# Two convolution units moved to just behind a barrier, and the last three weight tiles loaded ahead of a wait

## What was changed

CONV_LEAD = 7 takes the place of the 5 early units in the count behind the barrier. Units 5 and 6 run on TensorE, ScalarE and VectorE right behind the barrier's first small work, and TensorE and VectorE wait for the constants only after them. The 87 slots then hold 24 units, and the norm 5 as before. SyncE loads tiles 9 to 11 ahead of its wait for the sample state and of the w_o loads. Nothing that is computed changes.

```diff
--- before.py
+++ after.py
@@ -258,17 +258,17 @@
 CONV_KINDS = ("cg", "hv", "bg")
 CONV_GROUPS = [(0, 0), (0, 1), (0, 2), (1, 0), (1, 1), (1, 2), (2, 0), (3, 0), (2, 1), (2, 2), (3, 1), (3, 2)]
 CONV_STEPS = (9 + 6 + 6) * PAIRS
-CONV_EARLY = 5
-CONV_IN_WKV, CONV_IN_NORM = (3 * 29, 26 * KT), (20, (UNITS - CONV_EARLY - 26) * KT)
+CONV_EARLY, CONV_LEAD = 5, 7
+CONV_IN_WKV, CONV_IN_NORM = (3 * 29, 24 * KT), (20, (UNITS - CONV_LEAD - 24) * KT)
 
 
 def conv_first(n):
 
-    if n <= CONV_EARLY:
+    if n <= CONV_LEAD:
         return n * KT
-    n -= CONV_EARLY
+    n -= CONV_LEAD
     in_wkv, in_norm = min(n, CONV_IN_WKV[0]), min(max(n - CONV_IN_WKV[0], 0), CONV_IN_NORM[0])
-    return CONV_EARLY * KT + in_wkv * CONV_IN_WKV[1] // CONV_IN_WKV[0] + in_norm * CONV_IN_NORM[1] // CONV_IN_NORM[0]
+    return CONV_LEAD * KT + in_wkv * CONV_IN_WKV[1] // CONV_IN_WKV[0] + in_norm * CONV_IN_NORM[1] // CONV_IN_NORM[0]
 
 
 def finished_unit(n):
@@ -975,7 +975,7 @@
 
         def before_norm(chunk_step, conv_slot, slot):
 
-            n = CONV_EARLY
+            n = CONV_LEAD
             for name in PRODUCTS:
                 chunk_step(0, name, CHUNK)
                 conv_slot(n)
@@ -984,12 +984,12 @@
                 slot(0, f)
                 conv_slot(n)
                 n += 1
-            assert n == CONV_EARLY + CONV_IN_WKV[0]
+            assert n == CONV_LEAD + CONV_IN_WKV[0]
 
         HEAD_SCORED = [SCORE_SLOTS[1] + TOP_LAG + 1, SCORE_SLOTS[3] + TOP_LAG + 1]
 
         def front_to_head_0(slot, conv_slot):
-            n = CONV_EARLY + CONV_IN_WKV[0]
+            n = CONV_LEAD + CONV_IN_WKV[0]
             for f in range(NORM, HEAD_SCORED[0]):
                 slot(0, f)
                 conv_slot(n)
@@ -1081,12 +1081,12 @@
             sp.wait_ge(ops_loaded, 176)
             load_half(1)
 
+            for n in range(9, 3 * PAIRS):
+                conv_load(sp, t, d, n)
             sp.wait_ge(samp_chain, SAMP_STEPS)
             sp.wait_ge(t.samp_state_stored, 16)
             for kt in range(KT):
                 sp.dma_start(w_o[:, kt, :], d["w_o"][0, kt * P:(kt + 1) * P, :]).then_inc(const_loaded, 16)
-            for n in range(9, 3 * PAIRS):
-                conv_load(sp, t, d, n)
             for stored in t.conv_stored:
                 sp.wait_ge(stored, 16 * 4)
             load_yc(0)
@@ -1467,13 +1467,15 @@
                 pe.transpose(bank[half][0:R, 0:P], samp[:, half * R:(half + 1) * R], t.ident[:, :]).then_inc(samp_turned, 1)
             pe.sem_inc(v_used, RING)
             pe.sem_inc(sum_read, 1)
+
+            def conv_slot(n):
+                conv_products(pe, t, n)
+
+            for n in range(CONV_EARLY, CONV_LEAD):
+                conv_slot(n)
             pe.wait_ge(consts, N_CONSTS)
             pe.wait_ge(ops_loaded, 176)
             pe.wait_ge(samp_copied, 2)
-
-            def conv_slot(n):
-                conv_products(pe, t, n)
-
             before_norm(chunk_step, conv_slot, front_slot)
             front_to_head_0(front_slot, conv_slot)
             front_to_head_1(front_slot)
@@ -1902,11 +1906,13 @@
             vectors.start(dve)
             dve.tensor_scalar(alpha_eye[:, :], t.ident[:, :], ALPHA, None, ALU.mult).then_inc(eye_scaled, 1)
             front_dve.start(dve)
-            dve.wait_ge(consts, N_CONSTS)
 
             def conv_slot(n):
                 conv_vectors(dve, t, n)
 
+            for n in range(CONV_EARLY, CONV_LEAD):
+                conv_slot(n)
+            dve.wait_ge(consts, N_CONSTS)
             before_norm(chunk_step, conv_slot, front_slot)
             front_to_head_0(front_slot, conv_slot)
             assert t.conv_steps == CONV_STEPS
```

## The program it belongs to

```python
def short_conv_group(p_cv, conv_buf, conv_w):
    S = p_cv.shape[1]
    bg, cg, hv = jnp.split(p_cv, 3, axis=-1)
    z = cg * hv
    zp = jnp.concatenate([conv_buf.astype(z.dtype), z], axis=1)
    conv = sum(conv_w[j] * zp[:, j:j + S] for j in range(CONV_K))
    return bg * conv, zp[:, -(CONV_K - 1):]

def decoder_layer(h, shift_prev, conv_buf, wkv, lp):
    ...
    proj = h @ w_in
    prev_rw = shift_prev.astype(h.dtype) @ w_in[:, 3 * CONV_WIDTH:]
    y_cv, conv_new = short_conv_group(proj[..., :3 * CONV_WIDTH], conv_buf, conv_w)
    y_rw, wkv_new = rwkv7_group(proj[..., 3 * CONV_WIDTH:], prev_rw, wkv, mu, w0, w_up, a0, a_up,
                                g_up, k_k, k_a, r_k, gn_g, gn_b)
    mix = jnp.concatenate([y_cv, y_rw], axis=-1) @ w_o
    h1 = layer_norm(ALPHA * h + mix, ln1_g, ln1_b)
    h2 = layer_norm(ALPHA * h1 + peer_ffn(h1, w_q, sub_keys, peer_u, peer_v), ln2_g, ln2_b)
    return h2, h[:, -1], conv_new, wkv_new
```

## Where the time went without the edit

| what | value |
|---|---|
| median of three runs | 3496.35 us |
| profiled execution, its time | 3493.52 us |
| its span | 3491.8 us |
| TensorE busy, matmul | 3198.0 us (92%) |
| VectorE busy | 2406.0 us (69%) |
| GpSimd busy | 2115.6 us (61%) |
| stretch 300 to 350 us: TensorE busy, granted clock | 39.77 us, 0.86 |
| stretch 350 to 450 us: TensorE busy, granted clock | 100.00 us, 1.00 |
| stretch 450 to 500 us: TensorE busy, granted clock | 46.92 us, 0.97 |
| stretch 900 to 1000 us: busy share of the DMA engines | 1.03 |

### Its profile

The page is one execution under the profiler, slowest core; times in us unless marked ns, Lnnn a source line. Parts: engine busy times, 40 slices in busy tenths (PEclk is TensorE's granted clock), DMA queues, the critical chain, the costliest instruction groups (busy, mean ns, idle before and its releaser), DMA issues.

```text
span 3491.8 us, 52952 instructions
## 1 busy us (share of the span) xinstructions
PE 3198.0 (92%) x17651; PEld 1692.9 (48%) x17651; DVE 2406.0 (69%) x5831; ACT 854.4 (24%) x2031; POOL 2115.6 (61%) x2229
## 2 busy tenths in 40 slices
PE   4998998599999999999999999999999999989977
PEld 2665665454544454445444544454445454534422
DVE  5564324767767777777677767776777777877884
ACT  1322111023222322232222222322232223222221
POOL 0012910366677767766677667666776677776665
PEclk9999999899999999999999999999999999999999
DMA  4345132699999999999999999999999999999998
GB/s 156 109 115 153 49 127 74 209 355 387 409 408 394 395 408 408 395 393 408 405 390 392 408 408 394 398 409 399 394 395 408 404 399 388 408 408 363 408 374 313
DMA packets 381789, 1188.71 MB, mean 340 GB/s; under 512 B 49299, under 2 KB 96791, under 8 KB 381393
## 3 DMA queue, kind: packets, MB, share of 16 engines
q0 software_dynamic: 302112, 1099.09, 80.8%
q1 hardware_dynamic: 77680, 84.07, 7.3%
q10 hardware_dynamic: 1728, 2.16, 0.2%
HBM read 1161.67 MB, written 31.94 MB: 342 GB/s over the span
## 4 chain that ended last, share of the span: by engine, by line
PE 47%; DVE 15%; DMA 12%; issue 10%; POOL 5%; DVEq 1%; SPq 0%; ACT 0%; POOLq 0%
PE ep_ps L1437 30%; DMA rings<-in_peer_v_dram,idx 8%; PE front_ps L1305 8%; DVE rings L1816 4%; PE front_ps L1356 4%; DMA rings<-in_peer_u_dram,idx 3%; POOL rings L734 3%; PE ep_ps L322 2%; POOL w_o L1213 2%; PE front_ps L1374 2%; DVE top_places L1725 1%; DVE top_places L1728 1%; DVE others L1726 1%; DVE top_val L1727 1%; POOL w_o L1220 1%
## 5 line engine op out<-in xcount | busy, mean ns | idle before, releaser
L1437 PE MATMUL ep_ps<-rings,diag 128*128 128x512 f32 x4096 | 1993.9, 614 | 137.7 <-DMA rings<-in_peer_v_dram,idx 120.7
L734 POOL DMA_INDIRECT rings<-in_peer_u_dram,idx x1024 | 977.7, 955 | 665.1 <-issue 397.1
L1816 DVE CUSTOM_DVE_ANT_0 rings<-rings,x_ps 128x1024 f32<-128x1024 f32 x1024 | 1238.4, 1212 | 77.1 <-DMA rings<-in_peer_u_dram,idx 74.0
L734 POOL DMA_INDIRECT rings<-in_peer_v_dram,idx x1024 | 991.0, 968 | 368.4 <-issue 265.7
L1437 PEld LDWEIGHTS ep_ps<-rings,diag 128*128 128x128 f32 x4096 | 716.6, 191 | 911.6 <-issue 589.0
L1554 ACT ACTIVATE diag<-ident,act_v 128x128 f32<-128x128 f32 x1024 | 379.1, 393 | 557.7 <-PE ep_ps L1437 557.6
L1374 PEld LDWEIGHTS front_ps<-h1T,wq_ring 128*128 128x128 f32 x1728 | 216.2, 198 | 48.0 <-issue 48.0
L1374 PE MATMUL front_ps<-h1T,wq_ring 128*128 128x128 f32 (+1 forms) x1728 | 216.3, 278 | 1.2 <-issue 1.2
L492 PE MATMUL job_ps<-rings,w_ring 128*128 128x352 f32 (+2 forms) x672 | 208.6, 473 | 7.9 <-DMA w_ring<-in_w_in_dram 4.0
L1534 ACT ACTIVATE q_T<-front_ps 128x128 f32<-128x128 f32 (+1 forms) x144 | 38.3, 266 | 671.5 <-PE front_ps L1374 671.5
L322 PE MATMUL ep_ps<-rings 128*128 128x352 f32 x576 | 198.8, 480 | 3.1 <-DMA rings<-in_w_in_dram 3.1
(11 more groups left out here) (350 smaller groups left out, 3074.1 us busy)
## 6 DMA issues: line engine op xcount, KB each, us to landing
wq_ring<-scratch_wq_tiles SPq DMA_DIRECT2D x44, 512.0 KB, 7.3
rings<-in_peer_u_dram,idx POOLq DMA_INDIRECT x1024
rings<-in_peer_v_dram,idx POOLq DMA_INDIRECT x1024
ops<-scratch_op_blocks SPq DMA_DIRECT2D x35, 256.0 KB, 8.9
scratch_wq_tiles<-in_w_q_dram SPq DMA_DIRECT2D x16, 512.0 KB, 5.2
w_ring<-in_w_in_dram SPq DMA_DIRECT2D x12, 512.0 KB, 4.0
rings<-in_w_in_dram SPq DMA_DIRECT2D x12, 512.0 KB, 7.5
xrow<-in_x_prompt_dram SPq DMA_DIRECT2D x8, 512.0 KB, 3.7
```

The source lines that it names most:

```text
L734: return pool.indirect_dma_start(out=ring, out_offset=None, in_=table, in_offset=bass.IndirectOffsetOnAxis(ap=index, axis=0))
L1437: mm = pe.matmul(out_ps[:, half, :], diag[:, s % DIAGS, :], v[:, row % RING, half * 512:(half + 1) * 512], start=head == 0 and s == 0, sto ...
L1816: dve.tensor_tensor_reduce(u[:, row % RING, :], u[:, row % RING, :], x, 1.0, 0.0, ALU.mult, ALU.add, hu[:, par, s:s + 1]).then_inc(dots, 1)
```

## Timing with the edit

The kernel needs nearly the same time, 0.41% less.

The kernel with the change takes 3479.65 us (3475.84 to 3483.2), the kernel before, run beside it on the same chip, 3495.09 us (3492.49 to 3497.05). The ratio is 0.9959, with a 95% interval of 0.9948 to 0.997, so 14.3 us less by the ratio. The profiled execution has a span of 3477.9 us, against 3491.8 us.

A forecast was written before the change was run, and what follows sets the result against it. From the barrier to the first norm work, TensorE was taken to bound the kernel, except in two waits. Savings of 7.2 + 3.1 + 1.5 = 11.8 us gave 3484.5 us, range 3480 to 3491.5 us.

The forecast's parts named there:

- The idle time behind the barrier: TensorE's 7.24 us wait for GpSimd's last constant, ahead of the recurrence; two convolution units cover it, net 7.2 us saved.
- the slots give 11.0 us back: In the 87 recurrence slots, 192 matmul steps instead of 208 return the 11.0 us the two moved units take.
- move with the restart: Slow matmuls behind the barrier wait (2.71 us for four, against 1.38 us) shift with the recurrence's start; nothing counted for them.
- The late tile: Last convolution weight load, issued at 452.05 us; loading it earlier saves TensorE's 3.1 us wait and some 1.5 us slow matmuls.
- estimate of when the buffers come free: Ahead of SyncE's sample-state wait, only units freeing the buffers hold the last weight load, by about 430 us.
- The sum: Whole saving up to the norm: 7.2 us behind the barrier plus 3.1 and 1.5 us at the weight load, 11.8 us.
- The rest of the kernel only shifts: Norm, first scores and gathers hang on the TensorE chain with no start of their own, so the shift reaches the end.
- The range: Whole kernel's time: 3480 to 3491.5 us around a forecast of 3484.5 us.
- The strongest way to the other side: Thinner recurrence slots expose VectorE and ScalarE, 11.0 us isn't returned, the load's gain is lost: 3500 us; slower given 0.04.

## Looking back

### Why the prediction was right about the two idle times and somewhat low on the gain

The main cause of the 14.3 us (ratio 0.9959, interval 0.9948 to 0.997): in a stretch where TensorE sets the pace, the change removed its two idle times, 7.24 us behind the barrier and 3.08 us ahead of a late weight tile, together with the matmuls at the lower clock that followed each. The first idle time was filled with two units of the convolution (a unit is eight steps of its projection, 16 matmul instructions), taken from the 87 slots in which such steps stand between the products of the recurrence; the second went because the load of the tile was issued 40 us sooner. Neither part reaches this gain without the other: the units alone brought nothing, the loads alone 4.5 us in the trace. From the first work behind the barrier to the first norm matmul, called the stretch below, the trace shows 214.99 us before and 201.66 us after, 13.33 us less. The prediction named both idle times and summed 11.8 us.

**The idle time behind the barrier, predicted 7.2 us: right mechanism, mis-sized, 8.4 us.** The prediction had the two units take 11.0 us and the slots give 11.0 us back. They took 10.96 us, and pushed the recurrence's start from 7.88 to 11.38 us behind the first work, so by 3.5 us where 3.8 were forecast. The slots gave back only 9.4 us: six convolution matmuls took 2.04 us and four 1.45 us, so one costs 0.295 us in a slot at full clock, and 32 of them left. The mean of 345 ns that was used (198.8 us of busy time over 576 instructions) is higher: it also holds matmuls at the lower clock, and four in a slot take 1.38 us from start to start, 0.2 us more than four times 0.295. That is the first term that was mis-sized. The second is the step that failed outright: it counted nothing for the slow matmuls, since they would "move with the restart". Two recurrence products and eight convolution matmuls took 6.44 us before and 3.98 us after: 2.5 us gained. So -3.5 + 9.4 + 2.5 = 8.4 us. The two errors, 1.6 us too much for the slots and 2.5 us too little for the slow matmuls, partly cancel, and that the term came within 1.2 us owes something to luck. With one unit instead of two, 1.22 us of the wait stayed, the recurrence started as late as before, and it still ran at full clock: the unit had brought the clock back, where before nothing ran that could.

The granted clock shows it. These are slices of the trace behind the barrier, of the kernel before and then of the kernel after. The columns are the slice in us, its length, busy us of PE, PEld, DVE, ACT and POOL with their instructions, and last the granted clock of TensorE, the DMA share and GB/s.

```profile
330.00:332.50 2.50, 0.00 (x0) 0.00 (x0) 0.00 (x0) 0.00 (x0) 1.95 (x9) 0.50 1.00 225
332.50:335.00 2.50, 0.00 (x0) 0.00 (x0) 0.00 (x0) 0.00 (x0) 1.93 (x9) 0.50 1.11 237
335.00:337.50 2.50, 1.34 (x17) 1.25 (x18) 0.08 (x1) 0.00 (x0) 0.74 (x5) 0.50 1.12 319
337.50:340.00 2.50, 2.50 (x6) 1.03 (x7) 1.85 (x4) 0.00 (x0) 0.00 (x0) 0.50 1.01 205
340.00:342.50 2.50, 2.50 (x20) 1.66 (x20) 1.18 (x3) 0.00 (x0) 0.00 (x0) 0.69 0.84 166
342.50:345.00 2.50, 2.50 (x23) 1.60 (x22) 0.00 (x0) 0.38 (x1) 0.00 (x0) 1.00 1.04 240
```

```profile
327.50:330.00 2.50, 0.76 (x3) 0.73 (x4) 1.17 (x4) 0.31 (x2) 0.74 (x4) 0.81 0.01 2
330.00:332.50 2.50, 2.50 (x5) 1.36 (x5) 0.78 (x2) 0.18 (x1) 1.92 (x10) 0.51 0.95 216
332.50:335.00 2.50, 2.50 (x10) 1.61 (x9) 0.00 (x0) 0.00 (x0) 1.95 (x9) 1.00 1.05 232
```

In both kernels the clock has fallen by 330 us, around the barrier. Before, TensorE is idle at a clock of 0.50 (1.2 GHz), and its restart at 336.16 us runs at that clock until some point in the slice from 340.00 us. After, the units start at 329.66 us and the clock is at 1.00 (2.4 GHz) from 332.50 us on. The price of a low clock is paid either way, but after it falls on about three microseconds of work instead of five: the two units took 10.96 us, 1.5 us more than 32 times 0.295 us, against the 2.5 us lost before. Why the slow time behind the restart is as long as it is stays open; with the loads moved alone, behind the same wait, it cost 2.8 us. The Trainium skill, "TensorE: Matmul & The Clock Gate", section "What's actually happening", says that a gate sets the array's clock at half or full rate by how busy the array has been; by that rule work in the wait can bring the clock back before the recurrence starts, and this trace agrees (0.50 through the empty wait; 1.00 from 332.50 us on with the units, and the recurrence starts at 340.62 us).

**The late tile, predicted 3.1 + 1.5 us: right, 4.85 us.** The tile is the first of the last three weight tiles of the convolution. Before, TensorE's wait for it was 3.08 us, and the two matmuls, the product and the four matmuls behind it took 4.35 us; at full clock the same work takes 0.59 + 0.61 + 1.38 = 2.58 us, so 1.8 us were slow work. The granted clock was 0.50 in the slice from 465.0 to 467.5 us. After, neither is there. With the load moved alone, the stretch fell from 214.99 to 210.46 us, 4.5 us, as the slow work behind the barrier took 0.36 us more in that trace. The prediction's estimate of when the buffers come free held: the three issues ran from 412.15 to 427.65 us (it said about 430), and TensorE came to the first tile at 450.89 us (it said about 452).

**The sum, 11.8 us from two separate savings: low by 1.5 us in the stretch, and wrong in that the first part had no worth of its own.** That the sum came out near all the same is because both parts were changed at once. With the units moved alone the kernel took 3492.68 us, beside 3492.84 us of the kernel before (ratio 0.9999, interval 0.999 to 1.0008): TensorE came to the late tile early and waited 13.81 us for it, since the tile landed at 463.6 us whatever TensorE did, behind GpSimd's sample state and eight issues of another weight. Units alone lengthened the stretch by 2.4 us and loads alone shortened it by 4.5 us; together they shortened it by 13.3 us, 11.2 us more than the two alone add up to. A fixed landing time in the middle of the path had to go before anything gained ahead of it could pass.

**The rest of the kernel only shifts: held.** w_o started at 448.94 us (predicted 448), long before the products that read it at 539 us. From the norm to the sample's last product the trace shows 2925.50 us before and 2923.96 us after.

**The range: too narrow below.** The 3484.5 us were counted from 3496.35 us, the median of three executions of the kernel before; the median of five, with which the change is compared, is 3495.09 us, so 1.3 of the 4.9 us by which the forecast was high lie there. The measured ratio on 3496.35 us gives 3482.0 us, inside the range. Of the 15.4 us between the two medians (3495.09 and 3479.65), the stretch accounts for 13.3 us. The rest wasn't traced to any part of the change: the part from the norm on took between 2920.2 and 2925.7 us in the profiled executions of the six kernels, with no order by what was changed in them, and repeated times of the kernel before lay between 3488.3 and 3497.4 us. The lower edge of 3480.0 us left 4.5 us for the base, a mis-sized term and that spread together.

**The strongest way to the other side, 3500 us by emptier slots that lay bare VectorE's and ScalarE's part: didn't happen.** Behind its first work after the barrier TensorE waits for no other engine and no load up to the norm. With three units moved and 23 left in the slots, the stretch was 201.91 us, against 201.66 with two.

### What to carry to other kernels

When two idle times lie on one path, follow what ends the second before the first is priced: if it ends at a time of its own (a load that hangs on other engines), what is gained ahead of it is waited out again, and the two have to be removed together. Work that is moved into an idle time pays as far as it covers it (one unit left 1.22 us, a third brought nothing), and what it leaves behind gives back its own matmuls at full clock, not the mean of the profile's group. Where matmuls run slow behind a wait of TensorE, count them as part of the wait: here they cost 2.5 us behind 7.24 us and 1.8 us behind 3.08 us, and nothing behind the 1.22 us that one unit left.

### What was not expected of the hardware

The lower clock lasted through the wait and well into the restart: granted 0.50 from 330 to 340 us, for a wait that ended at 336.16 us. With one unit ahead, a wait of 1.22 us cost no clock: the first product behind it took 0.68 us, as at full speed. And the time from the norm to the last product differed by up to 5.5 us (2920.2 to 2925.7 us) between executions whose instructions there are the same, which is more than the 4.5 us and 2.4 us that the two single parts change; only the distance between two marks of the trace told them apart.
